# Alternating the second half of a step's up gathers with the first half of the next step's down gathers, in the experts stage of an encoder layer

## The chip, the cores and the metric

The kernel runs on one core of one Trainium2 chip, in fp32. Times are device microseconds (us) of one execution. The core's engines work side by side, each through a queue of its own: TensorE (PE: matmuls; PEld is its weight load), VectorE (DVE), ScalarE (ACT), GpSimd (POOL) and SyncE (SP). They wait for each other through semaphores. A gather is an indirect DMA: POOL issues it, and 128 rows of a table in HBM, picked by a column of indices, land in the 128 partitions of a buffer.

## The reference, cut to what matters

One encoder layer is applied to two sequences, of 256 and 1024 tokens: a token mixer with attention, and then PEER, a layer of 16,384 experts of one neuron each. For every token and each of 8 heads, two sets of 128 keys are scored, the best 16 pairs are picked, and the 16 experts they name are looked up:

```python
q = (hc @ w_query).reshape(t, PEER_HEADS, 2, KEY_HALF)
sh = jnp.einsum('thpd,hpkd->thpk', q, keys)
...                                  # top 16 of each half, then of the 256 sums
idx = i1 * N_KEYS + i2
gate = jax.nn.softmax(best_s, axis=-1)
u = expert_down[idx]
act = jax.nn.gelu(jnp.einsum('thkd,td->thk', u, hc), approximate=False)
wgt = gate * act
out = jnp.einsum('thk,thkd->td', wgt, expert_up[idx])
```

So each token and head needs 16 rows of 1,024 numbers of the table `expert_down` and the same 16 rows of `expert_up`.

## The kernel before, in words

Tokens are worked on in tiles of 128, one to a partition: two tiles of the short sequence, eight of the long one. The stages follow each other: modulation, projection, attention, retrieval for the short sequence, projection and attention for the long one (with the experts of the short one beside them), and last the experts stage for the long sequence (`experts`, L1381), the only one that the change touches.

The experts stage makes 64 steps, one for each tile and head. `n` is the step's number, `b` is `n` modulo 2 (two buffers for the index list `idx` and for what follows from it), `t` the tile; `e_next` is None in the last step alone. `steps` (L1433) gives the same order to every engine: step 0 by itself, then an outer loop over the tiles with an inner loop over pairs of steps.

In one step:

- POOL (step, L1508) waits for the list of this step (`idx_ready`), issues 16 down gathers into a ring of 8 buffers (`RING`, L1386) and then 16 up gathers into a second ring of 8. A gather moves 128 rows of 1,024 fp32 numbers, 524,288 bytes. Down gather s waits on `dotted` until the dot of the row eight places before it is done; up gather s waits on `upped` until PE has used the up row eight places before it. POOL takes all this in the order of its queue: behind a gather that waits, everything waits.
- DVE (step, L1567) takes the dot of each of the 16 down rows with the tokens (L1572) as it lands; in a step that begins a tile it then works out the residual of the tile before (L1602 to L1607). It weighs gates and activations (`wgt`, L1582) and spreads the weights over 16 diagonal matrices (`diag`, L1586, in two halves). Then it picks the experts of the **next** step (`retrieve`, L1563, with `pick`): some 30 small operations, of which the last writes the list `idx` (L1286) and raises `idx_ready`. In a step that begins a tile the layer norm of the tile before follows.
- ACT moves the next step's queries and scores out of PSUM (L1205, L1207, L1211), takes the GELU of the 16 dots (L1530) once all are there, and the exponentials for the next step's gates (L1216).
- PE first makes the next step's query and scores (L1182, L1188, L1193), then multiplies each of 16 up rows by its diagonal matrix into the sum `acc` (L1655), from the moment that `diag` is there. Each row is four matmul instructions in the trace.

In the order of the names below, d0 to d15 are the down gathers of a step, u0 to u15 its up gathers. POOL's order before is d0 ... d15, u0 ... u15, d0 ... of the next step. The gathers of the next step need its list, which DVE writes some 11 us after the weights of this step.

Of the kernel before, what the change touches and what calls it, by code (L numbers as in the profile page):

```python
# [33 lines left out]
TOPK = 16  # L34
# [24 lines left out]
def hold(eng):  # L59

    eng.nop(nofuse=True)
# [1319 lines left out]
def experts(nc, io, keep):  # L1381
# [4 lines left out]
    RING = 8  # L1386
    tile0, tiles = SEQS[1]
    prompt_tiles = SEQS[0][1]
    with ExitStack() as ctx:
        def sb(name, shape, dt=F32):  # L1390
            return ctx.enter_context(nc.sbuf_tensor(f"e_{name}", shape, dt))

        def sem(name):
            return ctx.enter_context(nc.semaphore(f"e_{name}"))
# [5 lines left out]
        rt = Retrieval(nc, keep, 1, sb, sem, ps)  # L1400
# [7 lines left out]
        down = sb("down", [P, RING, D])  # L1408
        up = sb("up", [P, RING, D])
        idx = [sb(f"idx{b}", [P, TOPK], U32) for b in range(2)]  # L1410
# [12 lines left out]
        down_in, up_in = keep["down_in"], keep["up_in"]  # L1423
        dotted, activated = sem("dotted"), sem("activated")
        diag_ready, upped = sem("diag_ready"), sem("upped")
# [7 lines left out]
        def steps(eng, step):  # L1433

            step(0, 0, 0, 1, 0, True)

            def heads(t, last):
                with eng.Fori(0, PH // 2 - 1) as p:  # L1440
                    for e in range(2):
                        step(t * PH + p * 2 + e + 1, 1 - e, t, p * 2 + e + 2, t, False)
                step(t * PH + PH - 1, 1, t, None if last else 0, t + 1, False)

            with eng.Fori(0, tiles - 1) as t:
                heads(t, False)
                step(t * PH + PH, 0, t + 1, 1, t + 1, True)
            heads(tiles - 1, True)
# [53 lines left out]
        @block.gpsimd  # L1502
        def _(pool):
            def gather(ring, table, index, landed):
                pool.indirect_dma_start(ring, None, table, bass.IndirectOffsetOnAxis(ap=index, axis=0)  # L1505
                                        ).then_inc(landed, 16)

            def step(n, b, t, e_next, t_next, start):  # L1508
                pool.wait_ge(rt.idx_ready, n + 3)
                hold(pool)  # L1510
                for s in range(TOPK):
                    pool.wait_ge(dotted, n * TOPK + s + 1)
                    hold(pool)
                    gather(down[:, s % RING, :], io["down"], idx[b][:, s:s + 1], down_in[s % RING])
                for s in range(TOPK):

                    pool.wait_ge(upped, n * TOPK + s + 1 + 2 * TOPK - RING)
                    hold(pool)
                    gather(up[:, s % RING, :], io["up"], idx[b][:, s:s + 1], up_in[s % RING])
            steps(pool, step)  # L1520

        @block.scalar
# [253 lines left out]
```

## Time and profile before

| | us |
|---|---|
| Runs before, median of 3 | 5055.6 |
| Lowest and highest of the 3 | 5046.85, 5061.03 |
| Profiled execution: span from its first to its last instruction | 5036.2 |
| PE busy in it | 3718.6 (74%) |
| DVE busy | 3125.4 (62%) |
| POOL busy | 2615.4 (52%) |
| ACT busy | 830.6 (16%) |

The profile gives the profiled execution's own time as its span only; what lies around the span in a run is seen by holding it against the median, 19.4 us above it. The shares are means over all stages. The experts stage begins with its first gather at 1,900 us and fills the rest of the span, so what the change does has to be read from a step of that stage: which wait ends last in front of each gather. A row of a timeline gives the start, the duration, the engine, the line, the operation, out<-in, and in brackets how long the engine had been idle and what released it ("issue": nothing that the profile shows).

### The profile page before, as it was taken

What the parts mean: (1) busy time and instruction counts of PE and PEld (TensorE: products, weight loads), DVE (VectorE), ACT (ScalarE), POOL (GpSimd) and SP (SyncE); (2) the same over time, 40 slices, a digit from 0 to 9 for tenths busy, and PEclk for the clock granted to TensorE, in tenths of its full rate; (3) what the DMA queues carried; (4) which work ended last, traced back from release to release, by engine and by line L of the source; (5) the groups of instructions that cost most, each with busy time, mean ns of one, the idle gap of its engine ahead of it and who ended that gap; (6) DMA issues with size and microseconds to landing.
All of it is one profiled execution on the core that took longest, in us unless ns stands there. A gap on an engine that the chain in (4) does not pass through costs nothing. (4 is left out here: it accounts for less than half of the span.)

```text
span 5036.2 us, 42559 instructions
## 1 busy us (share of the span) xinstructions
PE 3718.6 (74%) x10274; PEld 1961.6 (39%) x10274; DVE 3125.4 (62%) x7027; ACT 830.6 (16%) x1623; POOL 2615.4 (52%) x2632
## 2 busy tenths in 40 slices
PE   8865885798899955776776766767677676776776
PEld 2544442565556632333333333333333333333333
DVE  1229555577777756756657666666656657566674
ACT  0321100333333331101101011011101101011110
POOL 0000343455544435666666666666665666666665
PEclk9778897557755677888888888888888888888888
DMA  7411666767776668999999999999999999999997
GB/s 289 152 63 71 215 233 233 275 239 260 248 239 235 225 249 316 355 358 341 358 347 349 350 356 345 348 365 332 359 355 346 355 344 356 338 350 365 341 365 295
DMA packets 436053, 1499.70 MB, mean 298 GB/s; under 512 B 47316, under 2 KB 67796, under 8 KB 433620
## 3 DMA queue, kind: packets, MB, share of 16 engines
q0 software_dynamic: 368640, 1342.34, 72.8%
q1 hardware_dynamic: 51928, 128.60, 6.9%
q10 hardware_dynamic: 15360, 27.53, 1.5%
q14 instruction: 100, 0.82, 0.0%
q8 instruction: 25, 0.41, 0.0%
HBM read 1464.96 MB, written 33.33 MB: 298 GB/s over the span
## 5 line engine op out<-in xcount | busy, mean ns | idle before, releaser
L1655 PE MATMUL e_acc<-e_up,e_diag 128*128 128x512 f32 x4096 | 1931.7, 636 | 830.8 <-DVE e_diag L1586 830.8
L1572 DVE CUSTOM_DVE_ANT_0 e_down<-e_down,e_h_ps 128x1024 f32<-128x1024 f32 x1024 | 1249.0, 1221 | 1014.8 <-DMA e_down<-in_down,e_idx 971.8
L1655 PEld LDWEIGHTS e_acc<-e_up,e_diag 128*128 128x128 f32 x4096 | 832.8, 205 | 1889.6 <-issue 1849.2
L1505 POOL DMA_INDIRECT e_up<-in_up,e_idx x1024 | 1008.0, 984 | 777.1 <-PE e_acc L1655 602.0
L1505 POOL DMA_INDIRECT e_down<-in_down,e_idx x1024 | 962.8, 940 | 402.6 <-issue 301.7
L272 POOL DMA_INDIRECT w_in_a<-in_up,a_idx_up x192 | 218.4, 1137 | 357.4 <-DVE sums L303 275.9
L544 PE MATMUL p_acc<-w_in_a,p_h1t 128*128 128x512 f32 x640 | 293.9, 619 | 45.8 <-DVEq L465 45.7
L1205 ACT COPY e_q<-e_q_ps 128x256 f32<-128x256 f32 x64 | 23.8, 372 | 1656.4 <-PE e_q_ps L1182 1656.4
L303 DVE SCALAR_TENSOR_TENSOR sums<-w_in_a,a_wgt,sums 128x1024 f32<-128x1024 f32 x192 | 262.7, 1368 | 16.1 <-DMA w_in_a<-in_up,a_idx_up 9.3
L1049 PE MATMUL a_turn<-ident_sb,a_prob 128*128 128x128 f32 x784 | 185.0, 392 | 94.1 <-ACT a_prob_t L794 88.6
L288 DVE CUSTOM_DVE_ANT_0 w_in_a<-w_in_a 128x1024 f32<-128x1024 f32 x192 | 237.7, 1261 | 26.1 <-DMA w_in_a<-in_down,a_idx_down 25.9
L264 POOL DMA_INDIRECT w_in_a<-in_down,a_idx_down x192 | 214.2, 1116 | 71.7 <-issue 51.2
L1182 PE MATMUL e_q_ps<-w_in_a,e_h2t 128*128 (+1 forms) x1024 | 233.2, 381 | 16.1 <-DMA e_iota<-in_iota 16.1
L1041 PE MATMUL a_score<-a_k_t,a_q_t 64*128 64x512 f32 (+1 forms) x288 | 231.8, 945 | 13.3 <-DVEq L951 13.3
L1049 PEld LDWEIGHTS a_turn<-ident_sb,a_prob 128*128 128x128 f32 x784 | 129.0, 199 | 259.8 <-issue 183.6
L1182 PEld LDWEIGHTS e_q_ps<-w_in_a,e_h2t 128*128 128x128 f32 x1024 | 195.6, 191 | 69.7 <-issue 29.7
L747 POOL TENSOR_TENSOR a_merged<-a_x,a_rows 128x1024 f32<-128x1024 f32 x10 | 24.5, 2454 | 375.6 <-DVE a_x L969 375.6
L1063 PEld LDWEIGHTS a_out<-a_v_a,a_prob_t 128*128 128x128 f32 x1088 | 212.0, 296 | 0.0
L1063 PE MATMUL a_out<-a_v_a,a_prob_t 128*128 128x64 f32 x1088 | 211.0, 376 | 0.0
L544 PEld LDWEIGHTS p_acc<-w_in_a,p_h1t 128*128 128x128 f32 x640 | 126.0, 200 | 199.7 <-issue 199.5
L833 ACT ACTIVATE a_prob<-a_prob,a_neg_m 128x384 f32<-128x384 f32 (+2 forms) x160 | 129.6, 810 | 327.4 <-DVE a_neg_m L913 323.1
L1084 PE MATMUL a_score<-w_out_sb,a_merged_t 128*128 128x512 f32 x320 | 163.4, 662 | 2.3 <-issue 2.3
(206 smaller groups left out, 3549.7 us busy)
## 6 DMA issues: line engine op xcount, KB each, us to landing
wm<-in_w_mod SPq DMA_DIRECT2D x12, 2048.0 KB, 8.8
w_in_a<-in_w_in SPq DMA_DIRECT2D x4, 4096.0 KB, 19.0
e_down<-in_down,e_idx POOLq DMA_INDIRECT x1024, 6.5
e_up<-in_up,e_idx POOLq DMA_INDIRECT x1024, 6.1
w_in_a<-in_w_query SPq DMA_DIRECT2D x1, 8192.0 KB, 27.5
p_xt<-in_x_t SPq DMA_DIRECT2D x10, 512.0 KB, 3.1
scratch_qt<-p_qk_t ACTq DMA_DIRECT2D x10, 512.0 KB, 3.1
a_q_t<-scratch_qt SPq DMA_DIRECT2D x20, 256.0 KB, 6.4
```

The source lines that it names most:

```text
L264: pool.indirect_dma_start(self.down[:, slot, :], None, io["down"], bass.IndirectOffsetOnAxis(ap=self.idx_down[p][:, k:k + 1], axis=0)).the ...
L272: pool.indirect_dma_start(self.up[:, slot, :], None, io["up"], bass.IndirectOffsetOnAxis(ap=self.idx_up[p][:, k:k + 1], axis=0)).then_inc( ...
L288: self.nc.vector.tensor_tensor_reduce(self.down[:, slot, :], self.down[:, slot, :], self.h2[p], 1.0, 0.0, ALU.mult, ALU.add, self.dots[p][ ...
L303: self.nc.vector.scalar_tensor_tensor(out=total, in0=self.up[:, slot, :], scalar=self.wgt[p][:, k:k + 1], in1=total, op0=ALU.mult, op1=ALU ...
L544: mm = nc.tensor.matmul(acc[c][:, 0:w], h1t[b][:, k, :], rhs, start=(k == 0), stop=(k == DC - 1))
L1041: mm = nc.tensor.matmul(score[h % 2][:, c:c + n], q, rhs, start=True, stop=True)
L1049: mm = nc.tensor.transpose(turn[:, k, :], prob[h % 2][:, k * P:(k + 1) * P], ident[:])
L1063: mm = nc.tensor.matmul(out_ps[h % 2][:, 0:HD], prob_t[h % 2][:, k, :], v, start=(k == 0), stop=(k == n - 1))
L1182: mm = nc.tensor.matmul(self.q_ps[:, 0:self.QW], self.h2t[:, k, :], w_query[:, k, bass.ds(e * self.QW, self.QW)], start=(k == 0), stop=(k ...
L1505: pool.indirect_dma_start(ring, None, table, bass.IndirectOffsetOnAxis(ap=index, axis=0)).then_inc(landed, 16)
L1572: nc.vector.tensor_tensor_reduce(row, row, h2_ps[:], 1.0, 0.0, ALU.mult, ALU.add, dots[b][:, s:s + 1]).then_inc(dotted, 1)
L1655: mm = nc.tensor.matmul(acc[:, c * 512:(c + 1) * 512], diag[b][:, s, :], up[:, s % RING, c * 512:(c + 1) * 512], start=start and s == 0, s ...
```

## The change

POOL's order of gathers is rewritten; the other engines, the buffers, the semaphores and what each gather waits for stay. All 16 down gathers of step 0 go out ahead of the loop. A step then issues its up gathers u0 to u7; waits for the list of the next step; issues u8, d0 of the next step, u9, d1, and so on to u15, d7; and then d8 to d15 of the next step. In the last step there is no next list, no wait for it and no down gather.

```diff
+            def down_row(n, b, s):
+                pool.wait_ge(dotted, n * TOPK + s + 1)
+                hold(pool)
+                gather(down[:, s % RING, :], io["down"], idx[b][:, s:s + 1], down_in[s % RING])
+
+            def up_row(n, b, s):
+                pool.wait_ge(upped, n * TOPK + s + 1 + 2 * TOPK - RING)
+                hold(pool)
+                gather(up[:, s % RING, :], io["up"], idx[b][:, s:s + 1], up_in[s % RING])
+
             def step(n, b, t, e_next, t_next, start):
-                pool.wait_ge(rt.idx_ready, n + 3)
-                hold(pool)
-                for s in range(TOPK):
-                    pool.wait_ge(dotted, n * TOPK + s + 1)
+                for s in range(RING):
+                    up_row(n, b, s)
+                if e_next is not None:
+                    pool.wait_ge(rt.idx_ready, n + 4)
                     hold(pool)
-                    gather(down[:, s % RING, :], io["down"], idx[b][:, s:s + 1], down_in[s % RING])
-                for s in range(TOPK):
-
-                    pool.wait_ge(upped, n * TOPK + s + 1 + 2 * TOPK - RING)
-                    hold(pool)
-                    gather(up[:, s % RING, :], io["up"], idx[b][:, s:s + 1], up_in[s % RING])
+                for s in range(RING, TOPK):
+                    up_row(n, b, s)
+                    if e_next is not None:
+                        down_row(n + 1, 1 - b, s - RING)
+                for s in range(RING, TOPK) if e_next is not None else ():
+                    down_row(n + 1, 1 - b, s)
+
+            pool.wait_ge(rt.idx_ready, 3)
+            for s in range(TOPK):
+                down_row(0, 0, s)
             steps(pool, step)
```

## Rows read from the trace of the kernel before

**Rows 1.** The page: span, and GB/s in 40 equal slices of it.
```profile
span 5036.2 us, 42559 instructions
...
GB/s 289 152 63 71 215 233 233 275 239 260 248 239 235 225 249 316 355 358 341 358 347 349 350 356 345 348 365 332 359 355 346 355 344 356 338 350 365 341 365 295
```
**Rows 2.** Waits in 3562.87:3610.29, one step: us in total, times, longest us.
```profile
POOL e_up L1505 <- PE e_acc L1655: 9.0, 7, 3.9
```
**Rows 3.** Timeline of POOL in that step: d0, d15, u7, u8, u14, u15, next d0.
```profile
3562.87 0.94 POOL L1505 DMA_INDIRECT e_down<-in_down,e_idx  x1 [0.30 <-issue]
...
3581.54 0.94 POOL L1505 DMA_INDIRECT e_down<-in_down,e_idx  x1 [0.30 <-issue]
...
3591.51 1.17 POOL L1505 DMA_INDIRECT e_up<-in_up,e_idx  x1 [0.30 <-issue]
3596.55 0.94 POOL L1505 DMA_INDIRECT e_up<-in_up,e_idx  x1 [3.87 <-PE e_acc L1655]
...
3607.33 0.94 POOL L1505 DMA_INDIRECT e_up<-in_up,e_idx  x1 [0.78 <-PE e_acc L1655]
3609.04 0.94 POOL L1505 DMA_INDIRECT e_up<-in_up,e_idx  x1 [0.78 <-PE e_acc L1655]
3610.29 0.94 POOL L1505 DMA_INDIRECT e_down<-in_down,e_idx  x1 [0.30 <-issue]
```
**Rows 4.** Timeline of DVE in that step: last dot, weights, index list.
```profile
3588.79 1.22 DVE L1572 CUSTOM_DVE_ANT_0 e_down<-e_down,e_h_ps 128x1024 f32<-128x1024 f32 x1
...
3590.37 0.23 DVE L1582 SCALAR_TENSOR_TENSOR e_wgt<-e_gate_e,e_gate_r,e_acts 128x16 f32<-128x16 f32 x1 [0.27 <-DVE e_gate_r L1579]
...
3601.55 0.18 DVE L1286 SCALAR_TENSOR_TENSOR e_idx<-e_key_f 128x16 uint32<-128x16 f32 x1
```
**Rows 5.** Windows: busy us (x count) by engine, PEclk, DMA share, GB/s.
```profile
3580.00:3582.00 2.00, 0.16 (x2) 0.00 (x0) 1.95 (x3) 1.66 (x2) 1.39 (x2) 1.00 1.03 412
3582.00:3584.00 2.00, 0.00 (x0) 0.00 (x0) 1.90 (x5) 0.00 (x0) 1.42 (x2) 0.74 1.02 408
...
3600.00:3602.00 2.00, 2.00 (x6) 0.90 (x5) 1.56 (x3) 0.00 (x0) 1.05 (x1) 1.00 0.74 205
```
**Rows 6.** Timelines of DVE and POOL: the stage's first list and its first gather.
```profile
1899.12 0.17 DVE L1286 SCALAR_TENSOR_TENSOR e_idx<-e_key_f 128x16 uint32<-128x16 f32 x1
...
1900.14 1.14 POOL L1505 DMA_INDIRECT e_down<-in_down,e_idx  x1 [38.52 <-DVE e_idx L1286]
```
**Rows 7.** Landing of gathers 1, 5, 16, 24 after a pause (3516.17, 3521.14, 3534.84, 3544.80).
```profile
DMA to landing us min/median/max: 4.1/4.1/4.1
...
DMA to landing us min/median/max: 6.3/6.3/6.3
...
DMA to landing us min/median/max: 6.8/6.8/6.8
...
DMA to landing us min/median/max: 7.0/7.0/7.0
```
**Rows 8.** Timelines where a tile begins: last dot, weights, POOL's next d0.
```profile
3485.67 1.22 DVE L1572 CUSTOM_DVE_ANT_0 e_down<-e_down,e_h_ps 128x1024 f32<-128x1024 f32 x1
...
3491.22 0.23 DVE L1582 SCALAR_TENSOR_TENSOR e_wgt<-e_gate_e,e_gate_r,e_acts 128x16 f32<-128x16 f32 x1
...
3516.17 0.94 POOL L1505 DMA_INDIRECT e_down<-in_down,e_idx  x1 [5.26 <-issue]
```
**Rows 9.** Timeline of POOL: d15 of the first step and of the last.
```profile
1929.70 0.94 POOL L1505 DMA_INDIRECT e_down<-in_down,e_idx  x1 [0.30 <-issue]
...
4984.01 0.94 POOL L1505 DMA_INDIRECT e_down<-in_down,e_idx  x1 [0.30 <-issue]
```
**Rows 10.** Timelines of PE and ACT: a step's query, scores, last copy.
```profile
3574.42 3.62 PE L1182 MATMUL e_q_ps<-w_in_a,e_h2t 128*128 x16
3578.50 0.44 PE L1188 MATMUL e_qt_ps<-ident_sb,e_q 128*128 128x128 f32 x2 [0.46 <-ACT e_q L1205]
3579.48 0.68 PE L1193 MATMUL e_sc_ps<-e_keys,e_q_t 128*128 x4 [0.54 <-ACT e_q_t L1207]
...
3580.20 0.37 ACT L1211 COPY e_sc<-e_sc_ps 128x256 f32<-128x256 f32 x1 [0.85 <-PE e_sc_ps L1193]
```

## The prediction

> **What bounds the kernel now.** I began with the page's slices: from about 1,900 us to the end, some 62% of the span, the core moves 332 to 365 GB/s [rows 1] (but for its first and last slice). This is the experts stage, 64 steps of 32 gathers. Next I read who waits for whom in one ordinary step, and then laid the gathers of that step in order of time. GpSimd (POOL) waits 9.0 us in the step, all of it in front of up gathers, for TensorE (PE) [rows 2]; apart from that its gathers follow each other every (3581.54 - 3562.87) / 15 = 1.245 us [rows 3]. So I count a step from the last down gather, d15, to the next one, on five links:
> - d15 issued to its dot product started: 3588.79 - 3581.54 = 7.25 us [rows 3, 4];
> - last dot to the weights (L1582): 1.58 us [rows 4];
> - weights to the ninth up gather, u8, which waits until PE has used row 0: 3596.55 - 3590.37 = 6.18 us [rows 3, 4];
> - u8 to u15, each waiting for one more row of PE: 12.49 us, late in it one row in 1.72 us [rows 3];
> - u15 to the next d0 1.25 us, and then fifteen more down gathers, 18.67 us [rows 3].
>
> The sum is 47.42 us, which is what d0 to d0 shows (3610.29 - 3562.87). The index list of the next step is no link of this chain: it is written 11.18 us after the weights, at 3601.55, while POOL asks for it at 3610.29, 8.7 us later [rows 3, 4]. It was written before POOL came to it in all of the 63 changes of step.
>
> Neither the transfers nor PE set the pace over the whole step. While 24 gathers are issued back to back, the DMA engines are full, at 412 GB/s [rows 5]; in the part that PE paces they move 205 GB/s in one two-microsecond stretch. There lies the gap that the change means to fill.
>
> **The change, part by part.** No gather is added or removed, and each has the same wait and hold in front of it; only POOL's order changes. POOL obeys its queue in order, so what counts is where the wait for the index list now stands: after u0 to u7, in front of u8. Behind it are queued u8 to u15, which need nothing of that list, and behind these all 16 down gathers of the next step.
>
> 1. *The wait.* u0 to u7 still go out right after d15, the last of them 3591.51 - 3581.54 = 10.0 us after d15 [rows 3]. They need rows 8 to 15 of the step before to be used; by the working under D below that is done well ahead. Then POOL stands until the list is written. In the step shown u8 could go 6.18 us after the weights, but the list is written at 11.18 us. From the list's write to the first gather that had waited for it, POOL took 1900.14 - 1899.12 = 1.02 us, the one time that it really waited for this semaphore [rows 6]. So u8 goes 12.20 us after the weights, 6.0 us later than before.
>
> 2. *The rest of the step.* From u8 the queue holds 24 gathers up to d15 of the next step: 23 intervals of 1.245 us, 28.64 us. None should wait: PE has released row 0 by the time u8 goes, and then frees a row in 1.72 us, while up gathers now go out every 2.49 us. Down row 8 + k needs the dot of row k. The tightest is row 15: dot 7 belongs to a gather issued 10 us before d15 (eight intervals); with 7.0 us to land and a dot of 1.22 us it is ready about 1.7 us early [rows 4, 7].
>
> 3. *Landing of d15.* It is now the 24th gather of a run that begins with almost empty queues. Such a run stands in the trace: after a pause the first gather landed in 4.1 us, the fifth in 6.3, the 16th in 6.8 and the 24th in 7.0 [rows 7]. I take 7.05 us to the last dot. Its bounds are 4.1 us (the first of a run) and, above, one microsecond more than the longest of these, 8.0 us.
>
> 4. *Sum of a step.* 7.05 + 1.63 (mean of this link in ordinary steps, one of 1.58 in [rows 4]) + 11.20 (mean of the list's link) + 1.02 + 28.64 = 49.54 us, and 3.9 us more in the seven steps that begin a tile, where VectorE first does the residual: last dot to weights is 3491.22 - 3485.67 = 5.55 us there [rows 8]. Over 63 steps 63 x 49.54 + 7 x 3.9 = 3,148 us.
>
> 5. *Before.* From d15 of the first step to d15 of the last the trace has 4984.01 - 1929.70 = 3,054.3 us [rows 9], 48.48 a step: ordinary steps about 47.66 us, steps that begin a tile about 55. These lose more than the residual because POOL pauses where the outer loop goes back: 5.26 us in front of d0 in place of 0.30 [rows 8], so 5.0 us here and 27.5 us over six such places. In the changed order this pause falls in front of u0, when POOL has 10 us of waiting ahead of it anyway, and costs nothing; were that cover gone, it would add the 27.5 us back. That saving is in the sum, since the changed side has no such term.
>
> So the stage gets 3,148 - 3,054 = 94 us longer. The prologue (all 16 down gathers of step 0) and the last step (no list to wait for) run as before. The profiled execution has a span of 5036.2 us [rows 1]; with 94 us it is 5,130. The median of the runs, 5055.6, lies 19.4 us above that span, which I leave as it is: 5,150 us.
>
> *A rule of the skill weighed here.* In the stretch shown the engines keep 412 GB/s [rows 5], and the whole run of 24 gathers goes at nearly that pace. The Trainium skill, "DMA: Bandwidth & Descriptors", section "Where 436 GB/s comes from", says that for transfers between HBM and SBUF the HBM side binds at about 358 GB/s per core. By it the stage would already be at its limit, no order of the gathers could move it, and the time would stay. The trace disagrees for this core working alone. It is the page behind rival B.
>
> **The rivals.**
> - *B, the transfers set the pace (no change, 5,056 us).* If some 350 GB/s were a ceiling over the whole step, a later u8 would only shift bytes. For it: the slices lie close together [rows 1]. Against it: 412 GB/s while gathers queue up [rows 5]; at that rate 32 gathers of 524,288 bytes take 40.7 us, under both 47.7 and 49.5.
> - *C, faster.* Place: the landing of d15. Now eight down gathers are already dotted when the last eight go out, and the queue in front of them was emptied. If d15 then landed in the 4.1 us of a run's start, a step would be 46.6 us, the stage 94 - 63 x 2.95 = -92 us, and the time 4,964 us. It decides at 94 / 63 = 1.5 us, so at a landing under 5.55 us. Against it: the fifth gather of the run that starts empty already takes 6.3 us [rows 7], and d15 has 23 in front of it. A list that came 6 us earlier would do it too, but it hangs on the same dots, weights and selection as before.
> - *D, much slower: TensorE's clock.* In the alternating part an up row comes every 2.49 us and is used in 1.72, so PE rests 0.77 us between rows. At the lower of its two levels (1.2 GHz, 0.50 in the clock column) a row would take twice 1.72, 3.44 us. Counted from d15 of one step: weights at 8.7 us, u8 at 20.9, landed by 27.9, u15 landed by 45.3 and used by 47.0; the next query from its first matmul to the last copy on ScalarE takes 3580.57 - 3574.42 = 6.15 us [rows 10], so 53.2; ScalarE's activation of the next step's dots, queued behind these copies, is due at 49.5 + 7.05 + 1.22 = 57.8. The reserve is 4.6 us. At the lower level rows 8 to 15 would end at 27.9 + 8 x 3.44 = 55.4, the query (its 4.74 us of matmuls doubled) at 66.3, 8.5 us too late in every step: + 535 us, some 5,685. Against it: PE held the full 2.4 GHz through a stretch with 0.16 us of work in 2 us, and fell in the next one, with none [rows 5]; rests of 0.77 us are shorter. The Trainium skill, "TensorE: Matmul & The Clock Gate", section "A second HAM failure mode: psum-queue depth-cycling", tells that brief idling between groups of matmuls can make the clock swing; no row here shows that.
>
> **How the numbers follow.** The forecast (list in front of u8 holds POOL, +94 us) gets 0.84, B 0.05, C 0.08, D 0.03. What this kernel can tell from no change is about 0.3%, 15 us. Within the forecast: landing at 6.3 us instead of 7.05 gives 63 x 0.75 = 47 us less, 5,103; at 8.0 us 60 us more, 5,210; short pauses of POOL like those that make the mean interval of the down gathers 1.26 us instead of 1.245 add up to 22 us. I put 5,085 to 5,225. It leaves out B, C and D, 0.16, and little of the forecast. Faster 0.08, same 0.05, slower 0.87.
>
> **What would show it.** In the changed profile: POOL's idle time in front of up gathers is put down to VectorE's list (L1286), some 9 to 10 us in each step, and no longer to PE; the list to u8 is 1.0 us; u8 to d15 is 28.6 us without a gap; d15 lands in about 7 us; d15 to d15 is 49.5 us in ordinary steps; no pause in front of a down gather at a tile's start. The prediction is wrong if d15 lands in under 5.5 us (C), if d15 to d15 stays 47.7 us (B), or if the clock column shows 0.50 while rows 8 to 15 are used and ScalarE's copies come late (D).

## The result, and the profile after

The changed kernel takes 5172.1 us, the kernel before 5051.2 us (medians of 4 runs each; one execution of the changed kernel took 6,704 us at a lower granted clock and is left out of the ratio). The ratio is 1.024, with a 95% interval from 1.0215 to 1.0265: 121 us slower. The prediction was 5,150 us, between 5,085 and 5,225.

The part of an execution ahead of the experts stage differs by up to 31 us between the profiles (the stage's first gather goes at 1,900 us in that of before, at 1,904 in that of after, at 1,931 in one of the experiments), although its code is the same. What the order of the gathers is worth is therefore read best from the stage itself, from d15 of the first step to d15 of the last, 63 steps: 3,054.3 us before [rows 9], 5118.08 - 1934.49 = 3,183.6 us after, 129.3 us more. The timeline of POOL after:

```profile
1934.49 0.94 POOL L1505 DMA_INDIRECT e_down<-in_down,e_idx  x1 [0.30 <-issue]
...
5118.08 0.93 POOL L1505 DMA_INDIRECT e_down<-in_down,e_idx  x1 [0.31 <-issue]
```

One ordinary step, from d15 to d15, in POOL's timeline after (d15, u0, u7, u8, d0, u9, then u15 and the next d15):

```profile
3499.82 0.94 POOL L1505 DMA_INDIRECT e_down<-in_down,e_idx  x1 [0.30 <-issue]
3501.06 0.94 POOL L1505 DMA_INDIRECT e_up<-in_up,e_idx  x1 [0.31 <-issue]
...
3509.76 1.03 POOL L1505 DMA_INDIRECT e_up<-in_up,e_idx  x1 [0.31 <-issue]
3520.71 0.94 POOL L1505 DMA_INDIRECT e_up<-in_up,e_idx  x1 [9.92 <-DVE e_idx L1286]
3521.95 0.94 POOL L1505 DMA_INDIRECT e_down<-in_down,e_idx  x1 [0.30 <-issue]
3523.19 0.94 POOL L1505 DMA_INDIRECT e_up<-in_up,e_idx  x1 [0.31 <-PE e_acc L1669]
...
3538.10 0.94 POOL L1505 DMA_INDIRECT e_up<-in_up,e_idx  x1 [0.30 <-issue]
...
3549.28 0.94 POOL L1505 DMA_INDIRECT e_down<-in_down,e_idx  x1 [0.30 <-issue]
```

In front of u8 POOL stood idle for 9.92 us, and what released it is no longer PE [rows 3] but the list (L1286). The profile names the list in 33 of the 63 steps and PE in the other 30, but u8 goes 1.01 to 1.07 us after the list in every one of them (what the two names are worth is taken up under the first experiment). From u8 to the next d15 there is no gap. The links of VectorE in the same step (last dot, weights, list; the lines have moved by 14):

```profile
3506.79 1.22 DVE L1586 CUSTOM_DVE_ANT_0 e_down<-e_down,e_h_ps 128x1024 f32<-128x1024 f32 x1
...
3508.47 0.25 DVE L1596 SCALAR_TENSOR_TENSOR e_wgt<-e_gate_e,e_gate_r,e_acts 128x16 f32<-128x16 f32 x1 [0.37 <-ACT e_acts L1544]
...
3519.64 0.17 DVE L1286 SCALAR_TENSOR_TENSOR e_idx<-e_key_f 128x16 uint32<-128x16 f32 x1
```

So this step is 6.97 (d15 to the last dot) + 1.68 + 11.17 (weights to list) + 1.07 (list to u8) + 28.57 (u8 to d15) = 49.46 us. The windows of that step (PE, PEld, DVE, ACT, POOL busy; then clock, DMA share, GB/s) show what the wait costs the transfers, and how PE fares:

```profile
3510.00:3515.00 5.00, 4.89 (x6) 2.08 (x7) 4.83 (x22) 0.49 (x1) 0.79 (x1) 0.54 1.03 411
3515.00:3520.00 5.00, 5.00 (x13) 2.28 (x12) 4.31 (x14) 0.40 (x2) 0.00 (x0) 1.00 0.19 75
...
3530.00:3545.00 15.00, 11.06 (x23) 3.58 (x21) 7.27 (x11) 0.00 (x0) 11.34 (x13) 1.00 1.02 412
```

While POOL waits, the queues run dry: 75 GB/s in 3515 to 3520, where the order before moved 205 GB/s in a thin stretch of the part that PE paces [rows 5]. In the alternating part the engines are full at 412 GB/s. PE works 11.06 of 15 us there, with a short rest in front of each row (about 0.58 us, and 1.98 us for the row), at the full clock.

Where a tile begins, POOL's pause at the outer loop's end now stands in front of u0. The timeline there (d15, u0):

```profile
3604.17 0.94 POOL L1505 DMA_INDIRECT e_down<-in_down,e_idx  x1 [0.53 <-issue]
3610.46 0.94 POOL L1505 DMA_INDIRECT e_up<-in_up,e_idx  x1 [5.36 <-issue]
```

It is 5.36 us long, about as before in front of d0 [rows 8], and u8 still waits for the list afterwards: the pause does not delay u8. Whether it delays the landing of d15, issued right ahead of it, the experiments leave open.

### The profile page after: what moved, and what is told of

It reads as the page before. It is cut to its first block and busy times, and to the rows that moved or that the text cites. A ratio compares the mean times of both kernels' runs of the same rounds, so it can differ in the third digit from the quotient of the medians.

```text
span 5170.2 us, 42558 instructions
## 1 busy us (share of the span) xinstructions
PE 3830.5 (74%) x10274; PEld 1923.2 (37%) x10274; DVE 3122.0 (60%) x7027; ACT 830.2 (16%) x1623; POOL 2599.7 (50%) x2632
## 5 line engine op out<-in xcount | busy, mean ns | idle before, releaser
L1669 PE MATMUL e_acc<-e_up,e_diag 128*128 128x512 f32 x4096 | 2051.6, 648 | 840.0 <-DVE e_diag L1600 529.8
L1669 PEld LDWEIGHTS e_acc<-e_up,e_diag 128*128 128x128 f32 x4096 | 797.8, 205 | 2053.8 <-issue 1338.1
L1505 POOL DMA_INDIRECT e_up<-in_up,e_idx x1024 | 986.4, 963 | 964.9 <-DVE e_idx L1286 338.7
```

What stands on the lines that cost most here:

```text
L1669: mm = nc.tensor.matmul(acc[:, c * 512:(c + 1) * 512], diag[b][:, s, :], up[:, s % RING, c * 512:(c + 1) * 512], start=start and s == 0, s ...
```

## The experiments

All numbers of a stage below are from d15 of the first step to d15 of the last in one profiled execution; "step" is the mean of the 56 ordinary steps in it. Ratios are to the kernel before, timed beside it.

| kernel | up gathers ahead of the wait | runs, median us | ratio, 95% interval | stage us | step us |
|---|---|---|---|---|---|
| before | 16, no alternation | 5051 to 5060 (three medians) | | 3054.3 | 47.66 |
| after | 8 | 5172.1 | 1.024 (1.0215 to 1.0265) | 3183.6 | 50.00 |
| e1_block | 8, no alternation | 5194.6 | 1.0275 (1.0241 to 1.0309) | 3189.1 | 50.02 |
| e3_ahead2 | 10 | 5028.3 | 0.9951 (0.9934 to 0.9968) | 3027.9 | 47.58 |
| e7_ahead3 | 11 | 4954.2 | 0.9802 (0.977 to 0.9835) | 2957.3 | 46.39 |
| e2_ahead4 | 12 | 4905.8 | 0.9707 (0.9678 to 0.9736) | 2901.6 | 45.46 |
| e8_ahead5 | 13 | 4948.1 | 0.9777 (0.9744 to 0.9811) | 2943.0 | 46.13 |
| e6_ahead6 | 14 | 4965.7 | 0.9823 (0.9793 to 0.9853) | 2972.6 | 46.63 |
| e4_ownlist | no wait | 4819.6 | 0.9542 (0.951 to 0.9575) | 2825.2 | 44.28 |
| e5_small_loads | 8 | 5174.3 | 1.0234 (1.0207 to 1.026) | 3171.7 | 49.82 |
| e9_no_tokens | 8 | 5176.2 (one run) | | 3171.8 | 49.79 |

**The wait or the alternation?** The theory is the wait for the list in front of u8; the rival, that alternating the two tables costs something itself. The first experiment keeps the early wait and drops the alternation.

```diff
                 for s in range(RING, TOPK):
                     up_row(n, b, s)
-                    if e_next is not None:
-                        down_row(n + 1, 1 - b, s - RING)
-                for s in range(RING, TOPK) if e_next is not None else ():
+                for s in range(TOPK) if e_next is not None else ():
                     down_row(n + 1, 1 - b, s)
```

> The change without its alternation: u0 to u7, the wait for the next step's list, u8 to u15, then d0 to d15. The theory (the wait for the list stands in front of u8 on POOL's queue) expects the changed kernel's time, about 5,172 us: u8 still goes 12.2 us after the weights and 23 intervals of 1.24 us still follow up to the last down gather, so a step of 49.6 us. The rival (alternating itself costs: up rows reach PE only every 2.5 us, two tables are mixed) expects the time of before, about 5,050 us.

The step is the same as in the changed kernel, 50.02 against 50.00 us, and the stage 3,189 against 3,184. The median of the runs is 22 us longer; in the profiled execution as much lies ahead of the stage, whose first gather went at 1,926.7 us in place of 1,904.3. So the alternation costs nothing, and it does not gain anything either, as long as the wait stands where it does. In e1's timeline of POOL (u7, u8, u9, u15, d0) the gap is there as before, 9.93 us, and the profile puts it down to PE:

```profile
3534.04 1.03 POOL L1505 DMA_INDIRECT e_up<-in_up,e_idx  x1 [0.30 <-issue]
3545.00 0.94 POOL L1505 DMA_INDIRECT e_up<-in_up,e_idx  x1 [9.93 <-PE e_acc L1667]
3546.24 0.94 POOL L1505 DMA_INDIRECT e_up<-in_up,e_idx  x1 [0.30 <-issue]
...
3553.71 0.94 POOL L1505 DMA_INDIRECT e_up<-in_up,e_idx  x1 [0.30 <-issue]
3554.96 0.94 POOL L1505 DMA_INDIRECT e_down<-in_down,e_idx  x1 [0.30 <-issue]
```

VectorE's timeline of e1 says what it was: the list was written at 3543.92, 1.08 us before u8.

```profile
3543.92 0.18 DVE L1286 SCALAR_TENSOR_TENSOR e_idx<-e_key_f 128x16 uint32<-128x16 f32 x1
```

Two waits stand in front of u8, one behind the other, and PE's matmuls raise their semaphore all the time. The label took the later of two events; in e1 it names PE in 33 steps and the list in 30. The 1.01 to 1.07 us after the list, in all steps of both kernels, gives the true one.

**Without the wait.** The next experiment leaves the alternation as it is and takes the cause of the wait away.

```diff
-                if e_next is not None:
-                    pool.wait_ge(rt.idx_ready, n + 4)
-                    hold(pool)
...
-                        down_row(n + 1, 1 - b, s - RING)
+                        down_row(n + 1, b, s - RING)
```

> The change without any wait for the next list: each step's down gathers after the first use the list of the step before, so wrong experts are read; all else stays, the next list is still made. Theory: u8 goes 6.2 us after the weights and 23 intervals follow, a step of 43.6 us, 63 x 6.0 us less than the changed kernel: about 4,791 us. The rival (alternating costs) expects the changed kernel's 5,172 us, since the alternation is untouched. If the transfers set the pace at about 350 GB/s, a step cannot go under 47 to 48 us: about 5,050 us.

The step falls to 44.28 us and the run to 4819.6 (29 us above the expectation: its step was 0.7 us too short, with d15's dot 7.50 us after its issue and 28.95 us from u8 to d15). That excludes both rivals, the costly alternation and transfers that set the pace at some 350 GB/s. The windows view of e4 over 2,000 us of the stage has the DMA engines at 0.99 and 379 GB/s:

```profile
2400.00:4400.00 2000.00, 1569.91 (x3835) 740.83 (x3834) 1389.54 (x3191) 223.78 (x386) 1365.04 (x1424) 0.88 0.99 379
```

**How far the wait has to move.** In the changed order u8 to u11 need nothing of the list, and PE has freed their buffers by about the time that it is written. The wait moved behind them (the other distances differ in the number alone):

```diff
-                for s in range(RING):
+                AHEAD = 4
+                for s in range(RING + AHEAD):
                     up_row(n, b, s)
                 if e_next is not None:
                     pool.wait_ge(rt.idx_ready, n + 4)
                     hold(pool)
-                for s in range(RING, TOPK):
-                    up_row(n, b, s)
+                for s in range(RING + AHEAD, TOPK):
                     if e_next is not None:
-                        down_row(n + 1, 1 - b, s - RING)
-                for s in range(RING, TOPK) if e_next is not None else ():
+                        down_row(n + 1, 1 - b, s - RING - AHEAD)
+                    up_row(n, b, s)
+                for s in range(TOPK - RING - AHEAD, TOPK) if e_next is not None else ():
                     down_row(n + 1, 1 - b, s)
```

> The wait moved four up gathers later: u0 to u11, the wait for the list, then d0, u12, d1, u13, d2, u14, d3, u15 alternating, then d4 to d15. Theory: u8 goes 6.2 us after the weights again, u11 at 11.8, d0 at 13.1, 19 intervals up to the last down gather, 36.7 us after the weights; with 8.8 us from there to the next weights a step of 45.5 us, 63 x 4.1 us less than the changed kernel: about 4,912 us, under both kernels. The rival (alternating costs) expects no less than the time of before, 5,050 us. If the transfers set the pace, also about 5,050.

> The wait moved two up gathers later: u0 to u9, the wait for the list, then d0, u10, d1, u11 and so on to u15, then the rest of the down gathers. Theory: u8 and u9 go when PE frees their buffers; the list then still holds POOL until 12.2 us after the weights, 21 intervals follow, a step of 47.1 us, 63 x 2.5 us less than the changed kernel: about 5,013 us. The rival (alternating costs) expects between 5,050 and 5,172 us.

> The wait three up gathers later: u0 to u10, the wait, d0, u11 and so on. Theory: POOL is back at 11.3 us after the weights, waits for the list until 12.2, 20 intervals follow, a step of 45.8 us: about 4,960 us. If a step were worth the same for each gather moved ahead, on the line between two (5,028 us) and four (4,906 us): 4,967 us.

> The wait five up gathers later: u0 to u12, the wait, d0, u13, d1, u14, d2, u15, d3 to d15. Theory: the list is there when POOL comes to it; u12 goes 13.5 us after the weights, d0 at 14.7, 18 intervals follow, a step of 45.5 us: about 4,945 us, between four ahead (4,906 us) and six.

> The wait six up gathers later: u0 to u13, the wait, d0, u14, d1, u15, d2 to d15. Theory: the list is long there when POOL comes to it (u13 goes 15.2 us after the weights, at PE's pace), d0 goes at 16.4, 17 intervals follow, a step of 46.2 us: about 4,985 us, more than with four ahead, since PE's pace binds again. The rival (the less alternation the better) expects less than with four ahead, under 4,906 us.

With two, three and four gathers ahead the step gets shorter by 2.4, 1.2 and 0.9 us; with five and six it gets longer again, by 0.7 and 0.5. Two limits cross. Up to four, POOL waits for the list: each gather moved ahead of the wait is one interval of 1.24 us less behind it. From five on the list is there and POOL waits for PE, which frees a row every 1.72 us, 0.48 more than an interval. The kernel before is the end of this series, with all 16 ahead: 46.63 + 2 x 0.48 = 47.59 us, and its step took 47.66. With four, POOL is back from u11 at the moment that the list is written, as its timeline shows (u7, u8, u9, u10, u11, d0):

```profile
3571.93 1.12 POOL L1505 DMA_INDIRECT e_up<-in_up,e_idx  x1 [0.31 <-issue]
3576.65 0.94 POOL L1505 DMA_INDIRECT e_up<-in_up,e_idx  x1 [3.61 <-PE e_acc L1670]
3578.37 0.93 POOL L1505 DMA_INDIRECT e_up<-in_up,e_idx  x1 [0.78 <-PE e_acc L1670]
3580.09 1.04 POOL L1505 DMA_INDIRECT e_up<-in_up,e_idx  x1 [0.78 <-PE e_acc L1670]
3581.80 0.94 POOL L1505 DMA_INDIRECT e_up<-in_up,e_idx  x1 [0.68 <-issue]
3583.04 0.94 POOL L1505 DMA_INDIRECT e_down<-in_down,e_idx  x1 [0.30 <-PE e_acc L1670]
```
VectorE's timeline has that list at:
```profile
3581.90 0.18 DVE L1286 SCALAR_TENSOR_TENSOR e_idx<-e_key_f 128x16 uint32<-128x16 f32 x1
```

u11 went at 3581.80, the list came at 3581.90, d0 followed without a gap. This version beats both kernels: 0.9707 of the time before. The expectation that two ahead would take 5,013 us was 15 us too low, the one for six 19 us too high; 4,912 for four was 6 us off. The rival of six, the less alternation the better, falls: 4965.7 us, where it wanted less than 4,906.

**The 35 us that the sum lacked.** The stage is 35 us longer than the sum had it. The first attempt cut the plain transfers of each tile.

```diff
-                    sp.dma_start(rt.h2t[:], io["h2t"][t + tile0 + 1]).then_inc(rt.h2t_in, 16)
+                    sp.dma_start(rt.h2t[0:16], io["h2t"][t + tile0 + 1][0:16]).then_inc(rt.h2t_in, 16)
...
```

> The changed kernel with the four plain transfers that SyncE makes for each tile (tokens twice, residual, result) cut to 16 of 128 partitions, so the tiles of the long sequence after the first are computed on old data. Open is why the stage took 35 us longer than the sum said. Theory: these transfers now meet a full run of gathers and delay the landing of the gathers around them; then d15 lands in 7.2 us in place of 8.8 in the step before each tile's last and in place of 9.2 in a tile's second step, and the run at a tile's start loses its 1.3 us: 14 + 12 + 9 = 35 us less in the stage, about 5,137 us. Rival: the pauses of POOL and VectorE where the outer loop goes back delay those dots: then at most the 14 us go, 5,158 us, and the second steps keep 9.2 us.

Neither came out: 5174.3 us in all (the part ahead of the stage was 22 us longer in its profile), the stage 3171.7 us, 12 less, but not where either had them. In a tile's second step d15 took about 8.0 us in place of 9.1; in a tile's seventh it still took about 8.4. The view of a single gather, d15 of the fifth tile's seventh step, has after:

```profile
DMA to landing us min/median/max: 8.7/8.7/8.7
```
The same gather in e5:
```profile
DMA to landing us min/median/max: 8.5/8.5/8.5
```
And in e9_no_tokens:
```profile
DMA to landing us min/median/max: 7.1/7.1/7.1
```

That kernel, run once, leaves the two loads of tokens out altogether:

```diff
-                    sp.dma_start(rt.h2t[:], io["h2t"][t + tile0 + 1]).then_inc(rt.h2t_in, 16)
+                    sp.sem_inc(rt.h2t_in, 16)
...
-                    sp.dma_start(h2[:], io["h2"][t + tile0 + 1]).then_inc(h2_in, 16)
+                    sp.sem_inc(h2_in, 16)
```

> The changed kernel without the two loads of the next tile's tokens (1 MB, issued as d15 of a tile's seventh step goes out), so the later tiles are computed on old tokens; residual and result are moved as before. Theory: these loads alone make d15 land late there, so in the step before each tile's last d15 lands in 7.2 us as elsewhere, in place of 8.8: 8 x 1.6 = 13 us less in the stage (3,171 in place of 3,184 us from the first step's d15 to the last one's). Rival: leaving the inner loop delays it, since the cut to 16 partitions left 8.4 us: then 8.4 to 8.8 us stay.

In all seven tiles after which another is loaded, d15 of the seventh step now has its dot 6.9 to 7.2 us later, and the stage is 3171.8 us: these two loads cost 12 us, and nothing is left there for the end of the inner loop. A tile's second step keeps its 9.1 us here, since the result's store was left in. How much of that is the store and how much POOL's pause right behind d15 stays open: e5, with a small store, took away about 1.1 us, and in the last tile of the changed kernel, where no pause follows, d15 took 8.2 us.

## Why the prediction was right

The mechanism was right in each step, and so were most sizes (means of all 63 steps, the prediction's ahead):

- The wait: 12.22 us from the weights to u8 predicted (11.20 + 1.02), 12.23 measured (11.16 + 1.07).
- 24 gathers without a wait: 28.64 us predicted, 28.57 measured in ordinary steps. Where a tile begins it was 29.9, not foreseen. There POOL now comes back from the wait in the middle of VectorE's layer norm, and u8 took 1.16 us and d0 1.65 to issue in place of 0.94, in all seven places, which is 0.9 of the 1.3 us. POOL's timeline after (u8, d0) and VectorE's (L1636 to L1639):

```profile
3574.44 1.16 POOL L1505 DMA_INDIRECT e_up<-in_up,e_idx  x1 [13.33 <-PE e_acc L1669]
3575.90 1.65 POOL L1505 DMA_INDIRECT e_down<-in_down,e_idx  x1 [0.30 <-issue]
```
```profile
3574.66 0.81 DVE L1636 TENSOR_SCALAR e_z<-e_z,e_mv,e_lr 128x1024 f32<-128x1024 f32 x1
3575.51 1.23 DVE L1637 TENSOR_TENSOR e_z<-e_z,e_ln 128x1024 f32<-128x1024 f32 x1
3576.77 1.22 DVE L1639 TENSOR_TENSOR e_y<-e_z,e_ln 128x1024 f32<-128x1024 f32 x1
```
The moment counts, and not the table: in e1 it is u9, in d0's place, that takes 1.65 us, and in e4, where u8 goes before the layer norm, u8 takes 0.94.

- Last dot to weights: 1.63 and 1.63 in ordinary steps, 5.55 and 5.54 where a tile begins.
- d15 to the last dot: 7.05 predicted; the median was 7.17, but the mean 7.52. This is the term that was mis-sized: 63 x 0.47 = 30 us of the 35; the tile beginnings, 7 x 1.3 = 9 us, are most of the rest. A part of it could have been read in the trace of before: in the seventh step of seven of the eight tiles the dot of d15 came 8.6 to 9.8 us after its issue there already, and the prediction took the ordinary step for all. With e9 12 us of it are shown to come from the loads of tokens. The second step of a tile, 6.9 us before and 8.8 after in the mean, could not be read there, and its cause is open.
- The pause at the outer loop: predicted to be covered, and for u8 it was (it kept its 1.07 us after the list in those steps).

Rival B fell with e4 and e2: 379 GB/s over 2,000 us of the stage in e4, above the 350 that B took for a ceiling. The Trainium skill, "DMA: Bandwidth & Descriptors", section "Where 436 GB/s comes from", has about 358 per core; on this core, working alone, the measurement decides. Rival C fell with the landing: no step's d15 landed in under 6.6 us, and C needed one under 5.55. Rival D fell with the clock, though not as cleanly as it was put: while rows 8 to 15 were used the granted clock was 1.00 in 56 of the 63 steps. In the other seven, six of them steps that begin a tile, it fell to 0.50 for 3.4 to 6.8 us, after PE had rested for 2.0 to 3.5 us behind row 8. The windows of the rest and of the low stretch in one of them:

```profile
3582.40:3584.90 2.50, 0.00 (x0) 0.00 (x0) 1.23 (x2) 0.00 (x0) 1.89 (x3) 1.00 1.02 410
3586.40:3593.00 6.60, 6.00 (x8) 2.19 (x7) 3.39 (x5) 0.00 (x0) 4.91 (x6) 0.50 1.02 412
```

ScalarE's copies were late in none. The reserve was 4.6 us by the sum; in ACT's timeline after, the last copy of the scores ends at 3553.09 and the activation queued behind it runs at 3557.93, 4.84 us later (3.54 of it idle, since ACT loads a table of functions in between), and in no step was it under 4.78:

```profile
3552.72 0.37 ACT L1211 COPY e_sc<-e_sc_ps 128x256 f32<-128x256 f32 x1 [0.80 <-PE e_sc_ps L1193]
3553.11 1.28 ACT L1544 ACT_TABLE_LOAD   x1
3557.93 0.21 ACT L1544 ACTIVATE e_acts<-e_dots 128x16 f32<-128x16 f32 x1 [3.54 <-DVE e_dots L1586]
```

The bridge from the span to the runs was wrong, and by luck it helped. The 19.4 us between the profiled span of before and the median were taken for what lies around a span; the changed kernel's profiled run took 5172.0 us with a span of 5170.2, so only 1.8 us lie around it, and the profile of before was of a short execution. With 1.8 in place of 19.4 the forecast would have been 5,132 us: still in the range, but 40 us under the measured time in place of 22. The mechanism and the range stand on the sum; that the number lies as near as it does is in part luck.

## What to carry to other kernels

On a queue that is worked off in order, a wait belongs in front of the first instruction that needs it, and whatever does not need it and is ready by then goes ahead: count, for each instruction behind the wait, when its own buffer comes free. Here the same interleaving made the kernel 2.4% slower with eight up gathers ahead of the wait and 2.9% faster with twelve, and the best number could be read from the trace before: the buffer freed last before the list arrives (u11 due at 6.18 + 3 x 1.72 = 11.3 us, the list at 11.2). When two waits stand in front of one instruction, the releaser that a profile names should be held against the times of both.

## What the hardware showed that was not expected

Two plain loads of 64 KB each, to 16 partitions, delayed a gather in a full queue almost as much as two of 512 KB to 128 partitions: 8.5 against 8.7 us to land, 7.1 without them (to the dot, in the mean of the seven tiles, 8.4, 8.8 and 7.1). In the DMA view of e5 over 17 us around these loads, in 40 slices, the rate falls from some 410 GB/s to between 135 and 251 for four slices, 1.7 us:

```profile
GB/s 405 414 415 395 424 415 386 434 395 395 443 395 386 453 386 395 443 386 405 193 231 251 135 337 395 434 405 395 434 405 386 443 395 395 434 405 395 414 424 395
```

Around two full loads of the changed kernel (4255 to 4272) it does not fall:

```profile
GB/s 414 434 376 424 414 395 424 395 414 414 405 405 414 414 395 424 414 395 424 414 395 424 395 414 424 376 434 414 395 424 414 376 424 424 386 424 414 395 424 405
```

So the delay by the small loads comes with a lower rate, and that by the full ones does not; why is not shown.

A gather's issue on POOL takes longer while VectorE works on wide rows. In the changed kernel, from 1,950 us on, the 1,881 gathers that overlap none of VectorE's 1,024-wide operations on the diagonal matrices, the residual and the layer norm took 0.94 us to issue in the mean, the 143 that overlap one 1.15 us, and up to 1.99.
